# Hybrid encoder on one core: router logits in column strips, and three units of late projections made inside attention

**Profile.** The page is one execution under the profiler, slowest core; times in us unless marked ns, Lnnn a source line. Parts: engine busy times, 40 slices in busy tenths (PEclk is TensorE's granted clock), DMA queues, the critical chain, the costliest instruction groups (busy, mean ns, idle before and its releaser), DMA issues.

```text
span 2688.9 us, 44887 instructions
## 1 busy us (share of the span) xinstructions
PE 2620.5 (97%) x18504; PEld 2079.0 (77%) x18504; DVE 1668.9 (62%) x2123; ACT 1370.2 (51%) x1800; POOL 399.0 (15%) x422
## 2 busy tenths in 40 slices
PE   9999999999999999969999999999999999999997
PEld 7888888778877788857777777777777777777775
DVE  7212230866554566576777677766777667776888
ACT  3111220876664433325566556665566656666674
POOL 2211120000000244310110011001001100111444
PEclk9999999999999999979999999999999999999999
DMA  7567783686657744366878877888788878878984
GB/s 252 173 198 209 243 274 127 222 300 245 242 198 243 251 145 138 106 244 237 295 285 298 308 273 291 292 313 287 269 300 305 289 284 305 301 285 328 345 326 142
DMA packets 238347, 683.59 MB, mean 254 GB/s; under 512 B 20081, under 2 KB 66680, under 8 KB 233024
## 3 DMA queue, kind: packets, MB, share of 16 engines
q1 hardware_dynamic: 220608, 630.58, 64.8%
q0 software_dynamic: 17536, 50.14, 6.7%
HBM read 576.67 MB, written 103.95 MB: 253 GB/s over the span
## 4 chain that ended last, share of the span: by engine, by line
PE 50%; DMA 1%; DVE 1%; POOL 1%; issue 1%; ACT 1%; POOLq 0%; DVEq 0%; ACTq 0%
PE moe_strip L2554 12%; PE moe_up L2569 4%; PE moe_up L2570 4%; PE moe_up L2571 4%; PE moe_gate L2569 4%; PE moe_gate L2571 4%; PE moe_gate L2570 4%; PE moe_down L2569 4%; PE moe_down L2571 4%; PE moe_down L2570 4%; DMA out<-moe_norm_x 1%; POOL moe_minus_mean L2373 1%; DVE pieces_low L2785 1%; PE moe_up L2491 0%; PE moe_turn L2527 0%
## 5 line engine op out<-in xcount | busy, mean ns | idle before, releaser
L2785 DVE TENSOR_TENSOR pieces_low<-pieces_raw,pieces_high 128x1024 fp32r<-128x1024 f32 x768 | 893.8, 1220 | 349.3 <-PE moe_strip L2554 334.6
L2677 ACT ACTIVATE pieces_high<-pieces_raw 128x1024 fp32r<-128x1024 f32 x768 | 769.5, 1052 | 332.6 <-PE moe_up L2571 197.3
L2554 PE MATMUL moe_strip<-pieces_raw,pieces_xT_p 128*32 128x256 f32 x4096 | 227.9, 380 | 0.5 <-ACT pieces_xT_p L2689 0.5
L2569 PE MATMUL moe_gate<-pieces_high,pieces_xT 128*128 128x512 f32 x512 | 202.7, 396 | 2.2 <-DVE pieces_low L2785 1.5
L2569 PE MATMUL moe_down<-pieces_high,pieces_hdn 128*128 128x512 f32 x512 | 202.8, 396 | 0.2 <-DVE pieces_low L2785 0.2
L2569 PE MATMUL moe_up<-pieces_high,pieces_xT 128*128 128x512 f32 x512 | 202.9, 396 | 0.0
L2554 PEld LDWEIGHTS moe_strip<-pieces_raw,pieces_xT_p 128*32 128x32 f32 x4096 | 129.7, 110 | 93.8 <-issue 10.9
L2571 PE MATMUL moe_gate<-pieces_low,pieces_xT 128*128 128x512 f32 x512 | 199.7, 390 | 0.0
L2570 PE MATMUL moe_up<-pieces_high,pieces_xT 128*128 128x512 f32 x512 | 199.6, 390 | 0.0
L2570 PE MATMUL moe_gate<-pieces_high,pieces_xT 128*128 128x512 f32 x512 | 199.5, 390 | 0.0
L2571 PE MATMUL moe_down<-pieces_low,pieces_hdn 128*128 128x512 f32 x512 | 199.5, 390 | 0.0
(11 more groups left out here) (386 smaller groups left out, 5221.4 us busy)
## 6 DMA issues: line engine op xcount, KB each, us to landing
pieces_raw<-in_w_gate_e SPq DMA_DIRECT2D x128, 1024.0 KB, 5.2
pieces_raw<-in_w_up_e SPq DMA_DIRECT2D x128, 1024.0 KB, 7.1
pieces_raw<-in_w_down_e SPq DMA_DIRECT2D x128, 1024.0 KB, 5.2
bias_fx<-xs SPq DMA_DIRECT2D x40, 1024.0 KB, 5.3
fr_raw<-in_w_in SPq DMA_DIRECT2D x16, 1024.0 KB, 9.0
ws<-fr_late_split SPq DMA_DIRECT2D x32, 512.0 KB, 4.5
bias_fw<-ws SPq DMA_DIRECT2D x32, 512.0 KB, 9.2
mo_gates<-h SPq DMA_DIRECT2D x20, 512.0 KB, 4.3
```

Of the source, the lines that this page charges most:

```text
L2554: last = nc.tensor.matmul(strip_ps[j * CP:(j + 1) * CP, kind, :], x, raw[g % RAW][:, k * D + j * STRIP:k * D + (j + 1) * STRIP], start=sta ...
L2569: nc.tensor.matmul(to[:], x_k[:, kk, 0:CS], hi, start=(kk == 0), stop=False)
L2677: nc.scalar.activation(high[:, g % HI, cols], raw[g % RAW][:, cols], ACT.Copy).then_inc(hi_done, 1)
L2785: nc.vector.tensor_tensor(low[g % RAW][:, cols], raw[g % RAW][:, cols], high[:, g % HI, cols].bitcast(F32), ALU.subtract).then_inc(lo_done, 1)
```

**Starting point.**

| | before |
|---|---|
| median of 3 runs | 2688.53 us (2680.63 to 2689.81) |
| the profiled execution | 2690.67 us, its span 2688.9 us |
| PE busy | 2620.5 us, 97% of the span |
| DVE, ACT, POOL busy | 1668.9, 1370.2, 399.0 us |
| mean granted TensorE clock | 0.986 |

**Computes.**

```python
def trunk(x, ...):                       # for a prompt of 256 and a sample of 1024 tokens, D = 1024, float32
    x = layer_norm(x, ln_in_g, ln_in_b)
    h = x @ w_in[l]                      # 1024 -> 6144 columns = 12 slabs of 512
    q_na, k_na, v_na, q_hg, z_f, z_b, i_hg, g_hg, gate_na, gate_hg = jnp.split(h, splits, axis=-1)
    a_out = neighbourhood_attention(...) # 8 heads of 64, windows of 8 x 16 on a 16 x 64 grid
    o_hg = hgrn2_bidirectional(...)      # 4 heads of 128, gated recurrence in both directions
    r_out = (o_hg * silu(g_hg)) @ w_branch_hg
    mix = sigmoid(gate_na) * (a_out @ w_branch_na) + sigmoid(gate_hg) * r_out
    x = layer_norm(ALPHA * x + mix @ w_out, ln1_g, ln1_b)
    y = expert_choice_ffn(x, ...)        # aff = softmax(x @ w_router) over 16 experts, top-k tokens for each
    x = layer_norm(ALPHA * x + y, ln2_g, ln2_b)
```

**Change tried.** Two edits that share no instruction.

1. Units 0 to 2 (EARLY = 3) are made inside attention, a half unit at the end of rounds 19, 23, 27, 31, 35 and 39. VectorE evicts each. The PSUM bank for them comes from the scores (SBANKS from 4 to 3). On SP, `load_filler` moves ahead of the loads of pair 3, and loads of tiles 2 to 4 and three stores are added. The recurrence starts at unit 3, with 66 in place of 72 half units: FIRST_HALVES falls from 8 to 6, and `pairs(5)` of every head has one half unit in place of two.
2. `logits` swaps its operands: the router's 16 columns are the weights, the 128 tokens move, and block k goes to one of four column strips of the array (k % 4), two blocks summed in each. ScalarE copies the strips' 128x128 result to SBUF (`copy_parts`), and one matmul with a 0/1 matrix (`add_logits`) adds the four strips and turns them back. It stands after a third of the next `out(t, 1)`, or right behind the logits for tiles 7, 8 and 9.

```diff
+EARLY = 3
+EARLY_ROUNDS = range(19, 19 + 4 * 2 * EARLY, 4)
...
-    SBANKS, TBANKS = 4, 3
+    SBANKS, TBANKS = 3, 3
...
+                next_pair(2)
                 load_filler(sp)
+                next_pair(3)
+                load_tile(2)
+                store_unit(0)
                 sp.wait_ge(qk_done, (NA_HEADS // 2 - 1) * N)
                 load_first_head(sp)
+                load_tile(3)
+                store_unit(1)
+                load_tile(4)
+                store_unit(2)
...
+                def fill(i, half):
+                    if half == 0:
+                        pe.wait_ge(fx_in[i % 2], 16 * (i // 2) + 16)
+                        if i >= 1:
+                            pe.wait_ge(f_copied, i)
+                    for c in range(4 * half, 4 * half + 4):
+                        if i == 0:
+                            pe.wait_ge(fw_in[c], 16)
+                        hi, lo = fw[:, c, 0], fw[:, c, 1]
+                        nc.tensor.matmul(f_acc[:], fx[:, i % 2, 0, c, :], hi, start=(c == 0), stop=False)
...
                     if j >= 3:
                         values(j - 3)
+                    if j in EARLY_ROUNDS:
+                        fill(*divmod(EARLY_ROUNDS.index(j), 2))
...
-FIRST_HALVES = 8
-HALVES_AT = {"pairs": (1, 2, 2, 2, 2, 2, 1, 1), "turned": 1, "added": 2}
+FIRST_HALVES = 6
+HALVES_AT = {"pairs": (1, 2, 2, 2, 2, 1, 1, 1), "turned": 1, "added": 2}
...
-                evict(2)
+                evict(EARLY + 1)
                 take_level(0, 0)
                 evict(units_until(("first",)))
...
+                        if t >= 1 and t not in (SAMPLE_TILES, NT - 1) and x == 1 and k == KD // 2 - 1:
+                            add_logits(t - 1)
...
-                        last = nc.tensor.matmul(lg, x1T[:, k, :], wr[:, k, :], start=(k == 0), stop=(k == KD - 1))
-                    last.then_inc(lg_done, 1)
+                        strip = k % 4 * 32
+                        last = nc.tensor.matmul(lg_parts[strip:strip + NE, :], wr[:, k, :], x1T[:, k, :], start=(k < 4),
+                                                stop=(k >= 4))
+                    last.then_inc(parts_done, 1)
+
+                def add_logits(t):
+                    pe.wait_ge(parts_copied, t + 1)
+                    nc.tensor.matmul(lg, lg_in[:], add_parts[:], start=True, stop=True).then_inc(lg_done, 1)
...
+                def copy_parts(t):
+                    act.wait_ge(parts_done, t + 1)
+                    if t >= 1:
+                        act.wait_ge(lg_done, t)
+                    nc.scalar.activation(lg_in[:], lg_parts, ACT.Copy).then_inc(parts_copied, 1)
```

More of the change, by code:

```diff
@@ L694, in stage_attention @@
     SLOTS, PSLOTS = 6, 4
-    SBANKS, TBANKS = 4, 3
+    SBANKS, TBANKS = 3, 3
     BANK = 512
     sample_bias, prompt_bias = bias_views(table)
+    fw, fx, fw_in, fx_in, fx_half, f_copied, f_stored = filling
+    assert len(EARLY_ROUNDS) == 2 * EARLY and EARLY_ROUNDS[-1] < G // 2
     assert NA_DIM * 2 == P
@@ L824, in values @@
                     last.then_inc(pv_done, 1)
+                def fill(i, half):
[8 more added lines that the diff above has]
+                        nc.tensor.matmul(f_acc[:], fx[:, i % 2, 0, c, :], hi, start=(c == 0), stop=False)
+                        nc.tensor.matmul(f_acc[:], fx[:, i % 2, 0, c, :], lo, start=False, stop=False)
+                        last = nc.tensor.matmul(f_acc[:], fx[:, i % 2, 1, c, :], hi, start=False, stop=(c == KD - 1))
+                    last.then_inc(fx_half, 1)
                 for j in range(G // 2 + 3):
@@ L1073, in _ @@
                 heads_begin = {units_until((hd - 1, "added")): hd for hd in range(1, HG_HEADS)}
-                for i in range(HERE):
+                for i in range(EARLY, HERE):
                     if i in heads_begin:
@@ L1115, in fill @@
                         return
-                    i, half = divmod(done[0], 2)
+                    i, half = divmod(done[0] + 2 * EARLY, 2)
                     done[0] += 1
@@ L1534, in stage_mix_out @@
         tp = [s.ps(f"tp{n}", [P, 512]) for n in range(2)]
-        small = s.ps("small", [P, 256])
-        lg, at = small[:, 0:NE], small[0:AFF_ROWS, P:2 * P]
+        small = s.ps("small", [P, 384])
+        lg, at, lg_parts = small[:, 0:NE], small[0:AFF_ROWS, P:2 * P], small[:, 2 * P:3 * P]
         s.semaphores += w_ready
@@ L1539, in stage_mix_out @@
         spare = s.sb("spare", [P, D])
+        lg_in, add_parts = s.sb("lg_in", [P, P]), s.sb("add_parts", [P, NE])
+        parts_cleared, parts_chosen, parts_done, parts_copied = (s.sem(n) for n in (
+            "parts_cleared", "parts_chosen", "parts_done", "parts_copied"))
         gates_in, x_ready = s.sems("gates_in", 2), s.sems("x_ready", 2)
@@ L1823, in _ @@
                         logits(t - 1)
+                        if t >= NT - 1:
+                            add_logits(t - 1)
                     if 0 <= t < NT - 1:
```

49 lines of the change are left out of this document (37 added, 12 removed).

**After the run.** About level: a run takes 0.48% more time than it did.

The changed kernel takes 2699.89 us in the median of 5 runs (2695.43 to 2702.29), the kernel before 2686.59 in 5 runs of the same session: ratio 1.0048, 95% interval 1.0034 to 1.0063, or some 13 us slower (9 to 17). The forecast was 2692 with a range of 2677 to 2704. The profiled execution took 2699.89 us, 9.2 more than the profiled one of before (2690.67). The profiled execution of before lies 4.1 us above its median, that of the changed kernel on its median; that is why the traces show 9 us and the medians 13.

What follows compares the result with a forecast made beforehand. TensorE was taken to bound every stage touched. Attention +22.2, recurrence -13.2 and mix -5.9 sum to +3.1 us on the profiled 2690.67, 2693.8; that execution lies 2.1 above the median, so 2692 us, range 2677 to 2704.

Steps and rivals of the forecast that it cites:

- First half unit: Attention, behind round 19: its weight blocks land late, TensorE stands 5.5 us, then runs at low clock: +7.9 us, bounds 0 and 10.
- What can lie beside other work ... I take half, -2: Attention: half units absorb part of TensorE's 4.2 us of waits for ScalarE's copies: -2 us, bounds 0 and 4.2.
- Three banks at nothing: Attention: giving up the fourth score bank costs nothing in the steady rounds.
- Head 0: Recurrence: two half units removed ahead of it give nothing; TensorE waits 6.6 us in `pairs(2)`, then low clock, +2.4 us.
- Head 2 and head 3: Recurrence: each 2.7 us shorter by a half unit; head 2's stall goes, -6.4; head 3 waits more for loads, +1.4.
- The four half units behind `pairs(5)`, one a head, come back in full: Recurrence: removing one half unit in each of four heads saves its whole time, -10.9 us.
- Mix: Router logits by strips: a middle tile's logits and sum take 1.0 us in place of 1.7; -5.9 us, bounds -3 and -8.
- The rival that switching the array drains it: Mix: changing the tiling mode drains TensorE twice a tile, so strips save 3 us less, 2695; chance 0.07.
- the stall that stays: Recurrence, head 2: the stall expected to go remains, +6.4 us, 2698; chance 0.10.
- heads that don't give back: Recurrence: the chain of levels, not TensorE, sets the heads, so the 10.9 us stay, 2703; chance 0.12.
- The filler's lateness: Attention, first half unit: +7.9 us for late loads; the rival had the filler in time, 2684; chance 0.17.
- attention hid nothing: Attention: rival that half units sit in slack, all but 2 of the 16.3 us go, 2678; chance 0.12.

Runs made afterwards that it cites:

- ten-first kernel: Changed kernel with ten half units ahead of head 0 in place of six and one behind `pairs(4)` in place of two: 2696.19 us, ratio 1.0046.
- three banks: Kernel before with three score banks in attention in place of four, nothing else changed: 2684.18 us, ratio 0.9996.
- strips alone: Kernel before with only the mix stage's router strips added; attention and recurrence as before: 2677.35 us, ratio 0.9971.
- filler early: Changed kernel with the filler's loads issued ahead of pair 2's loads: 2696.93 us, ratio 1.0041.
- tile first: Changed kernel with the unit tile loaded ahead of the head's loads where heads 1 and 3 begin: 2704.63 us, ratio 1.0067.
- copy last: Changed kernel with VectorE's copy of a finished unit at the end of its round, behind value copy and divisions: 2696.59 us, ratio 1.0043.
- spread: Changed kernel with two of the four loads of heads 2 and 3 (q and v) issued one unit later each: 2699.59 us, ratio 1.0065.
- the last one: Changed kernel with half units after rounds 24 to 39, unit copy at round's end, head loads spread and ten half units ahead of head 0: 2688.92 us, ratio 1.0014.
- the units alone: Changed kernel with the old logits, so only the units inside attention and the lighter recurrence: 2706.74 us, ratio 1.0082.
- the late rounds: Changed kernel with the six half units after rounds 24, 27, 30, 33, 36 and 39: 2694.10 us, ratio 1.0027.
- all remedies: Changed kernel with half units after rounds 24 to 39, unit copy at round's end and head loads spread, without ten first: 2692.57 us, ratio 1.0043.

**Why the prediction came near, and where its steps failed.**

The forecast's side of the 0.5% line and its range held, with the time 8 us above it. But the prediction also said when it would be wrong: if the recurrence did not shorten by about 13 us beside an attention longer by about 22. It shortened by 6.3 beside an attention longer by 27.3, so by its own sign the account of where the time goes was wrong. In the profiled pair attention was 5.1 too low and the recurrence 6.9; that the sum missed by only 6.1 is in part luck, as 2.9 us came from the clock at the start of mix, which no step had.

**First half unit: right in mechanism, 2.1 short.** +7.9 was given, 10.0 measured (upper bound 10): TensorE stood 7.45 us where 5.5 was worked out. The block landed at 525.4, where 523.9 was worked out, and the low clock followed as in the earlier trace rows. Moving the loads (4.36 us for pair 2 instead) and moving the rounds (gone, 2.06 us for pair 3 instead) both show that this is DMA traffic.

**"What can lie beside other work ... I take half, -2": failed.** Nothing was absorbed. Waits for ScalarE went from 4.2 to 5.5 us, those for VectorE from 0.5 to 1.7, and from round 20 on the other five half units made attention 14.55 us longer (64.00 in place of 49.45), 2.91 each and not 2.72. The reasoning that ScalarE and VectorE catch up during a half unit took their small waits for a lag that could be caught up. The trace after shows TensorE waiting for ScalarE 18 times, 17 before. VectorE's copy was said to "fall into its slack"; standing ahead of the value copy it cost 0.6 us. With the copy last and the rounds late the six still cost 16.5 us beside the wait for pair 3, 2.76 each: the full price.

**Three banks at nothing: right**, 0.9996.

**Head 0: right in this trace.** The first two half units gave nothing. The place before `pairs(2)` is reached 39.65 us into the stage before and 39.82 after; head 0 is 97.0 and 96.9. The wait was 5.78 where 6.6 was given. Ten first take it away, as they should if VectorE's gather sets it. In four other traces with this recurrence head 0 took 97.9 to 99.1 us, so it may even cost a microsecond or two; why is not shown.

**Head 2 and head 3: right in the profiled pair.** 2.7 + 6.4 = 9.1 was given for head 2, 8.8 measured; 1.3 for head 3, 1.1 measured. Both lean on this one trace of before. Its stall in head 2 was the longest of three (4.03, 3.18, 3.08) and in the third the clock did not fall, so against three banks head 2 gives 5.7. In head 3 the waits for tiles and blocks grew by 0.2 us (2.7 to 2.9), not by 1.4; the rest is a fall of the clock behind 2.21 us.

**"The four half units behind `pairs(5)`, one a head, come back in full": failed in head 1.** It was to be 2.7 us shorter and is 3.8 longer (2.7 in the four other traces with this recurrence): a miss of 6.5, nearly all of the recurrence's (-13.2 given, -6.3 measured; some -4 between the means of the traces). I had moved unit 19 through the list for head 2 and not looked where unit boundaries fall in head 1. With 15 half units a head, head 1 begins inside a unit. That brings a tile's need one half unit forward, right behind the head's four loads: 3.13 us, then 2.76 of low clock. It also makes ScalarE stand 3.43 us for its eviction. The prediction had named this second effect and put it aside with "the margin is larger there". Each hides the other: without the first the second costs 2.1 us of wait and 1.2 of clock, and the timed result does not move. The ten-first kernel brings the eviction back in its place and leaves 0.73 us of the stall.

**Mix: right, a little short in time.** Given -5.9. The two traces show -7.3 for the logits and what follows. In executions whose mix began at the same clock (0.72 or 0.73), from its first matmul to the first one behind the router's picks, it took 311.9 us with the old logits (three banks) and 306.7 to 307.1 with strips (strips alone, filler early, tile first, copy last, spread): -5.0. Timed, the strips give -7.8 (-11.0 to -4.6), which holds both. The rival that switching the array drains it would have left 2.9 of the 5.9. A change of shape does cost something here: 0.09 us going into the strips (0.32 in place of 0.23) and 0.02 coming out (0.34 in place of 0.32), in each middle tile alike, where the rival had 0.32 for both. The added matmul, which keeps the shape, begins after 0.23 as any other. The Trainium skill, TensorEngine Tiling (Array Packing), section Tiling Modes, states that a change of the tiling mode drains TensorE; the trace agrees that there is a price, 0.11 us a tile, and does not show that a drain is what makes it.

**The rivals.** By the time alone, the stall that stays (2698) and heads that don't give back (2703) both came nearer than the forecast. The second one's outcome is real in head 1 alone, and not by its mechanism: a late tile and a late eviction held the head up. The filler's lateness stayed; attention hid nothing; the stall at head 2 did not stay but came to head 1.

What stays open is why the ten-first kernel is by time no better than the changed one (1.0046 and 1.0048) when its recurrence is 5.5 us shorter in the trace. Its mix began at a clock of 0.76, the changed kernel's at 1.00, which is some 1.5 us of it; the rest is within the intervals. Open too is why the strips give 7.8 us timed and 5.0 in traces.

**What to carry to other kernels.**

Filler moved out of a stage saves only where no chain of another engine stood behind it, and into a stage that is bound by the same engine it costs its full price: here six half units cost 16.5 us with the waits out of the way, and the recurrence gave back 1 to 6 as first dealt and 8 to 12 with ten first. When a list of work pieces changes its length, walk through every boundary that the new parity moves (the tile needed next, the eviction waited for), not only through the one that you hope to mend. And a transfer that takes its queue microseconds to issue is a sign of a burst just ahead of it; here reordering only handed the wait to the next in line, while spreading the burst took it away, without a gain in time that could be measured.

**What the runs showed of the hardware.**

The clock at the start of mix, behind the same barrier of 2.76 us and with the same units first, was granted at 0.50, 0.72 to 0.76 or 1.00 over the first 6 us from one kernel to another (0.50 in the kernel before and in the last one, 1.00 in the changed one, the units alone and the late rounds). It moves a profiled time by up to 2.9 us and is not a property of the strips. The length of an idle time does not tell by itself whether the clock falls. It fell behind 1.76 us at the start of the spread kernel's recurrence, behind 2.12 in its head 1, and behind 3.13 and 5.78 in the changed kernel; it stayed full behind 2.90 in attention with all remedies, 3.08 in head 2 with three banks, and 3.58 at the start of the recurrence of tile first. So the same wait has two prices here, and one trace shows only one of them.

SP is held at the issue of a DMA behind a burst: 0.32 us when little stands ahead of it, 2.98, 3.56 and 7.09 us behind the head's loads, for a tile or a store alike.

A column strip pass of 128 columns in fp32 took 0.035 us (16 in 0.56), near the recurrence's 0.033 of the earlier trace rows. Changing the array's shape from 128*128 to 128*16 put the next matmul 0.32 us behind the last one in place of 0.23, and from 128*128 to 128*64 the same (into `pairs(0)` of head 0 in the kernel before, 595.64 to 595.96).
